# Moving the emptyings of v's second half one place up in VectorE's order

### Which function is being tuned?

```python
hn = rms_norm(x, norm_mix)
proj = hn @ w_in + b_in
q, k, v, o, ig, fg, cb, cc, cx = jnp.split(proj, SPLIT_POINTS, axis=-1)
...
log_i = ig.astype(jnp.float32)
log_f = jax.nn.log_sigmoid(fg.astype(jnp.float32))
h_m = mlstm_chunkwise(qf, kf, vf, log_i, log_f).reshape(b_sz, s_len, D_MLSTM)
y_m = (jax.nn.sigmoid(o.astype(jnp.float32)) * h_m).astype(x.dtype)
y_c = short_gated_conv(cb, cc, cx, conv_w)
x = x + jnp.concatenate([y_m, y_c], axis=-1) @ w_out
...
    b_cum = jnp.cumsum(lf, axis=-1)                 # in mlstm_chunkwise
    ...
        m_new = jnp.maximum(g_c + m_st, ml_c)
        decay = jnp.exp(g_c + m_st - m_new)
        w = jnp.exp(a_c - m_new[..., None])
```

### What does the change do?

The four emptyings of v's second half each stand one place earlier in VectorE's order. Tile 0 comes ahead of the row chain (before: behind its second scan), tile 1 behind the second scan (before: behind `rows[4]`), tile 2 behind `rows[4]` (before: behind `gate_o(1, 1)`), tile 3 behind `gate_o(1, 1)` (before: behind `gate_o(1, 2)`). No instruction is added or removed, and no other engine's program changes.

```diff
--- before.py
+++ after.py
@@ -1443,6 +1443,7 @@
                 gate_o(1, 0)
 
                 step = S_("row_step")
+                v_evac(1, (0,))
                 dve.wait_ge(S_("soft_step"), 3 * b + 3)
                 dve.scalar_tensor_tensor(out=rows[7][:, :], in0=RB[0:H, :], scalar=0.0, in1=rows[6][:, :],
                                          op0=ALU.min, op1=ALU.subtract).then_inc(step, 1)
@@ -1453,7 +1454,7 @@
 
                 dve.tensor_tensor_scan(rows[1][:, :], rows[7][:, :], SC[0:H, :], mp[:, 0:1], ALU.add, ALU.max
                                        ).then_inc(step, 1)
-                v_evac(1, (0,))
+                v_evac(1, (1,))
                 dve.wait_ge(step, 7 * b + 4)
                 dve.tensor_tensor(rows[2][:, :], SC[0:H, :], rows[0][:, :], ALU.subtract
                                   ).then_inc(S_("rows_a_ready"), 1)
@@ -1471,7 +1472,7 @@
                 dve.tensor_tensor(rows[4][:, :].rearrange("h (c t) -> h c t", c=CT),
                                   rows[2][:, :].rearrange("h (c t) -> h c t", c=CT),
                                   r_end.broadcast_to([H, CT, P]), ALU.add).then_inc(S_("rows_w_ready"), 1)
-                v_evac(1, (1,))
+                v_evac(1, (2,))
                 dve.wait_ge(S_("decay_ready"), b + 1)
                 idb = ident[0:H, 0:H].unsqueeze(1).broadcast_to([H, CT, H])
                 dve.tensor_tensor(dg[:, 0], dm[:].unsqueeze(2).broadcast_to([H, CT, H]), idb, ALU.mult
@@ -1481,9 +1482,8 @@
                 dve.wait_ge(step, 7 * b + 7)
                 dve.sem_inc(S_("diag_ready"), 1)
                 gate_o(1, 1)
-                v_evac(1, (2,))
+                v_evac(1, (3,))
                 gate_o(1, 2)
-                v_evac(1, (3,))
                 gate_o(1, 3)
                 dve.wait_ge(S_("cols_done"), b + 1)
                 dve.tensor_copy(cols[:], STA[:, 0, 0:5 * CT * H]).then_inc(S_("cols_ready"), 1)
```

### What did one profiled run look like?

How to read it: one execution, slowest core, us unless ns; L and a number is a source line. 1 busy time by engine, 2 the same in 40 slices (tenths; PEclk the granted TensorE clock), 3 DMA queues, 4 the chain that set the end, 5 groups by cost and what they waited for, 6 DMA issues and landing times.

```text
span 2065.7 us, 29853 instructions
## 1 busy us (share of the span) xinstructions
PE 1986.2 (96%) x11060; PEld 1593.5 (77%) x11060; DVE 741.6 (36%) x1752; ACT 324.5 (16%) x756; POOL 556.4 (27%) x593
## 2 busy tenths in 40 slices
PE   6999999999999999999999699999999999999996
PEld 5888658888578885688875588888888888888884
DVE  3165435554353653346541422222222222222222
ACT  1011110111100211102111012221121112221120
POOL 5123021131040330212310133333333333333332
PEclk9999999999999999999999699999999999999998
DMA  3521412122312125121112688888988888888983
GB/s 146 211 80 64 173 72 83 64 80 107 138 64 80 62 79 186 62 79 66 62 51 93 232 305 318 319 329 322 339 331 328 318 320 320 319 323 333 344 320 119
DMA packets 76274, 394.56 MB, mean 191 GB/s; under 512 B 10579, under 2 KB 10836, under 8 KB 44320
## 3 DMA queue, kind: packets, MB, share of 16 engines
q1 hardware_dynamic: 45456, 291.43, 38.6%
q0 software_dynamic: 25984, 85.28, 10.7%
q10 hardware_dynamic: 4752, 16.80, 2.0%
HBM read 333.38 MB, written 60.10 MB: 190 GB/s over the span
## 4 chain that ended last, share of the span: by engine, by line
PE 93%; DVE 2%; issue 2%; POOL 1%; ACT 1%; DMA 0%; DVEq 0%; POOLq 0%; ACTq 0%
PE ps_proj L461 23%; PE ps_proj L630 11%; PE ps_proj L473 9%; PE ps_proj L682 7%; PE ps_proj L684 7%; PE ps_state L702 5%; PE ps_num L702 5%; PE ps_scores L684 3%; PE ps_rows L684 3%; PE ps_scores L682 3%; PE ps_rows L682 3%; PE ps_num L707 3%; PE ps_num L665 1%; PE ps_state L500 1%; PE ps_rows L588 1%
## 5 line engine op out<-in xcount | busy, mean ns | idle before, releaser
L473 PE MATMUL ps_proj<-ww,hnT 128*128 128x256 f32 (+1 forms) x1024 | 226.8, 382 | 4.4 <-DVE vx L1423 4.3
L682 PE MATMUL ps_proj<-hnT,wo 128*128 128x160 f32 x1024 | 226.9, 303 | 0.7 <-ACT hnT L845 0.7
L630 PE MATMUL ps_proj<-wo,yT 128*128 128x512 f32 x512 | 224.1, 593 | 0.0
L684 PE MATMUL ps_proj<-hnT,wo 128*128 128x160 f32 x1024 | 223.5, 300 | 0.0
L473 PEld LDWEIGHTS ps_proj<-ww,hnT 128*128 128x128 f32 x1024 | 193.3, 190 | 35.6 <-DVE vx L1423 7.3
L630 PEld LDWEIGHTS ps_proj<-wo,yT 128*128 128x128 f32 x512 | 96.0, 190 | 112.6 <-issue 112.4
L682 PEld LDWEIGHTS ps_proj<-hnT,wo 128*128 128x128 f32 x1024 | 166.7, 191 | 13.9 <-issue 13.9
L684 PEld LDWEIGHTS ps_proj<-hnT,wo 128*128 128x128 f32 x1024 | 167.7, 191 | 0.0
L461 PE MATMUL ps_proj<-hnT,ww 128*128 128x256 f32 x640 | 154.6, 385 | 1.4 <-DVE hnT L1146 1.0
L461 PEld LDWEIGHTS ps_proj<-hnT,ww 128*128 128x128 f32 x640 | 120.0, 192 | 20.3 <-issue 2.5
L1706 DVE TENSOR_TENSOR kT<-qT,ps_proj 128x160 f32<-128x160 f32 x64 | 17.7, 317 | 297.0 <-ACT qT L857 297.0
(11 more groups left out here) (307 smaller groups left out, 3157.0 us busy)
## 6 DMA issues: line engine op xcount, KB each, us to landing
wo<-in_w_gu SPq DMA_DIRECT2D x128, 1024.0 KB, 7.2
ww<-in_w_slots SPq DMA_DIRECT2D x52, 1024.0 KB, 4.9
og<-in_w_dn SPq DMA_DIRECT2D x32, 1024.0 KB, 5.6
vx<-in_w_dn SPq DMA_DIRECT2D x32, 1024.0 KB, 8.6
xin<-in_x SPq DMA_DIRECT2D x16, 512.0 KB, 5.0
hnT<-in_xT SPq DMA_DIRECT2D x8, 1024.0 KB, 9.0
xres<-in_x SPq DMA_DIRECT2D x16, 512.0 KB, 3.5
hn_rows<-hn ACTq DMA_DIRECT2D x16, 512.0 KB, 2.7
```

The lines of the kernel that those rows point to most:

```text
L473: mm = pe.matmul(PROJ[:, n % 2, 0:w], hnT[:, k, t * P:(t + 1) * P], slot_weights(slot, k, 0, w), start=(k == 0), stop=(k == KT - 1))
L630: mm = pe.matmul(PROJ[:, n % 2, :], yT[:, k, t * P:(t + 1) * P], wo[:, k, half * 512:(half + 1) * 512], start=(k == 0), stop=(k == KT - 1))
L682: pe.matmul(GU[m][:, 0:CAP], wo[:, kt, m * P:(m + 1) * P], xT[:, kt, :], start=(kt == 0), stop=(kt == KT - 1), skip_group_check=True)
L684: mm = pe.matmul(GU[m][:, CAP:2 * CAP], wo[:, kt, FF + m * P:FF + (m + 1) * P], xT[:, kt, :], start=False, stop=(kt == KT - 1), skip_group ...
```

### What were the times without the change?

| | |
|---|---|
| median of 3 runs | 2068.16 us (2067.43 to 2068.41) |
| the profiled execution's own time | 2067.49 us |
| its span in the profile | 2065.7 us |
| TensorE (PE) busy | 1986.2 us, 96% |
| VectorE (DVE) busy | 741.6 us, 36% |
| ScalarE (ACT) busy | 324.5 us, 16% |
| GpSimd (POOL) busy | 556.4 us, 27% |
| share of the chain that ended last | PE 93%, DVE 2%, issue 2% |
| mean granted TensorE clock | 0.981 |

### What was predicted before the run?

The prediction took TensorE to set the end, waiting on VectorE's emptyings of two PSUM banks in v's second half. Four batches at 1.4 to 1.48 us gave 5.6 to 5.9 us less: 2062.4 us, range 2061.0 to 2064.9 us.

### Faster or slower?

Change in run time: -0.33%.

The changed kernel takes 2059.88 us (median of 6 runs, 2059.28 to 2061.57), the kernel before in the same series 2067.80 us (6 runs, 2066.90 to 2068.64). The ratio is 0.9967 with a 95% interval of 0.9957 to 0.9977: faster, by 6.8 us (4.8 to 8.9 us) by the ratio and by 7.9 us by the medians.

The account below looks back on a forecast made before the run.

Parts of the forecast that it names:

- The releases, one by one: Second half of v: tile 0's emptying frees the third tile's bank at 399.86 us; later emptyings end before TensorE asks.
- The term that was mis-sized: TensorE in v's second half: 1.4 to 1.48 us lost per batch, so 5.6 to 5.9 us less over four.
- The range: Whole kernel: 2061.0 to 2064.9 us around a predicted 2062.4 us.
- The price: VectorE's row chain: starts some 0.35 us later because tile 0's emptying now stands ahead of it.
- the prediction's way to end slower: Delayed row chain releases column transposes and first chunk: 4 x 0.35 us added, 2069.6 us; slower had chance 0.02.
- VectorE's backlog: VectorE ahead of the first chunk: 1.33 us idle at 417.04 us lets it follow TensorE by nearly the whole gain.

Follow-up runs that it names:

- The repetition: The change run again without any edit, against the kernel before: 2060.26 us against 2066.86 us, ratio 0.9971 (0.9959 to 0.9983).

### Why the direction was right and the range missed

**Why the kernel became faster.** TensorE stood still in v's second half because its two PSUM banks were emptied late: the emptyings stood in VectorE's order behind its row chain (the serial work on the gates' rows), and GpSimd's work beside it made that chain longer. With the emptyings one place up it runs there without a gap: from the gates' transposes to the columns' transposes it takes 16.51 us in every batch, where it took 18.00, 17.97, 18.01 and 18.29 us. That is 6.23 us over four batches, and 6.4 us against a second trace of the kernel before. The ratio of the whole, 0.9967 (0.9957 to 0.9977), says 6.8 us. In batch 1 no part of the gain was given back behind the stretch: the offset between the two traces stays at 2.74 to 2.75 us from the columns' transposes to the last matmuls of the output projection.

**The releases, one by one (right).** The prediction had tile 0's emptying (an emptying is VectorE's copy out of the PSUM bank) release TensorE's third tile and tile 1's the fourth, with tile 2's needed by the conv product that follows. With only tile 0 moved, nothing was won in this stretch (72.44 us in sum, like before): the wait went over to the fourth tile. With tiles 0 and 1 moved, 2.2 us of the 6.2 us were still missing, and the conv product waited. With tiles 0, 1 and 2 moved and tile 3 left in its old place, the stretch again took 16.51 us in every batch: tile 3's move does no work.

**The term that was mis-sized (wrong).** The sum of the prediction is one term, "1.4 to 1.48 us a batch, four times", read from batch 1 alone. Measured: 1.49, 1.46, 1.50 and 1.78 us, so 6.2 us instead of 5.6 to 5.9 us. This explains 0.3 to 0.6 us of the miss and no more: 2068.16 us less 6.2 us is 2061.9 us, which still lies in the predicted range. The other 2.0 us down to the measured 2059.88 us lie outside the term (see "The range").

One batch in four differs, and the trace of before shows how. In its last batch VectorE's first scan began 0.01 us ahead of GpSimd's first sum instead of behind it. The scan took 1.21 us, as it does alone, and the sum 2.26 us instead of 1.27 us. The later sums then hit other links of the row chain: the small step L1469 (4x4 numbers) took 1.18 us instead of 0.15 us. So there it was tile 1's emptying that came too late, where the prediction had counted all four waits as tile 0's (VectorE, GpSimd, then TensorE):

```profile
959.14 1.21 DVE L1451 TENSOR_TENSOR_SCAN x<-cmask,hn 4x512 f32<-4x512 f32 x1
...
964.59 1.18 DVE L1469 TENSOR_TENSOR dm<-x,mp 4x4 f32<-4x4 f32 x1
965.70 0.67 DVE L1471 TENSOR_TENSOR hn<-x 4x512 f32<-4x512 f32 x1
966.30 0.41 DVE L1423 TENSOR_TENSOR vx<-ps_proj,bias 128x256 f32<-128x256 f32 x1
```

```profile
959.15 2.26 POOL L964 TENSOR_TENSOR xres<-ww 128x512 f32<-128x512 f32 x1 [63.63 <-DMA ww<-in_w_slots]
```

```profile
966.76 3.72 PE L473 MATMUL ps_proj<-ww,hnT 128*128 128x256 f32 x16 [1.14 <-DVE vx L1423]
```

It is not always the last batch: in a second trace of the same kernel the scan came first in the third batch (18.30 us), and the fourth took 17.94 us. The view of waits gives 4.3 us in four waits for all batches; it names the idle time of the matmuls alone, and the stretch is the better measure of what a wait costs.

**The price (its start right, its end wrong).** The row chain was to start 0.35 us later, and the emptyings behind its links were reckoned 0.35 us later with it. It starts 0.36 us later (4.87 instead of 4.51 us behind the gates' transposes in batch 1), but the making of `rows[4]` near its end (L1471, with the change L1472) comes 11.55 us behind them where it came at 11.53 us. The first scan took 1.81 instead of 2.14 us: it had been waiting for GpSimd's first sum, and the emptying went into that wait. So the prediction's way to end slower, that the later chain sets the pace and 1.4 us are added, did not come about. With the change, batch 1 (GpSimd, then VectorE):

```profile
399.14 1.27 POOL L964 TENSOR_TENSOR xres<-ww 128x512 f32<-128x512 f32 x1 [64.24 <-DVE vx L1423]
```

```profile
399.50 0.13 DVE L1450 COPY mp<-mp 4x1 f32<-4x1 f32 x1
399.66 1.81 DVE L1452 TENSOR_TENSOR_SCAN x<-cmask,hn 4x512 f32<-4x512 f32 x1
```

**The cause that the prediction did not name.** The prediction put the late emptying down to its place behind the scans alone. It had a second cause: GpSimd's weight sums, which ran beside the row chain and stretched it. With the old order on VectorE, and only these sums started later, the first scan took 1.21 us in all four batches, and the stretch 67.50 us in sum. That is 4.8 of the 6.2 us, without moving an emptying; the old order alone, with no sums beside it, cost the other 1.5 us. The two changes remove the same stall, so their gains overlap; both together were not run.

**VectorE's backlog (right).** VectorE was to follow the earlier TensorE by using up its 1.33 us of idle time ahead of the first chunk. In batch 1 that fell to 0.18 us, so little of it is left for a further gain.

**The range (wrong).** Its lower end, 2061.0 us, left too little room for scatter outside the stretch. Two traces of the unchanged kernel differ there by 1.7 us and two of the changed one by 2.4 us, and the kernel before, over 28 runs, spans 2060.06 to 2068.79 us. Over all eight traces, of six kernels, the time outside the stretch runs from 1989.2 to 1995.0 us. The medians' 7.9 us are 6.2 to 6.4 us of shown gain; the remaining 1.5 to 1.7 us fit this scatter, but no trace places them, so their cause stays open. The repetition gave 6.6 us by its medians. Between runs of the same mean granted clock the two kernels' average times differ by 7.4 us at 0.981 (15 runs of the kernel before, 5 of the change) and by 6.3 us at 0.984 (11 and 3).

Part of the scatter is the clock behind the batch borders. At the third border, with a mean granted clock of 0.82 over the 16 us from its first matmul (the kernel before), the time between the third batch's columns and the fourth's gates was 261.42 us; with 0.90 (a second trace of the change) it was 260.30 us. By the Trainium skill ("TensorE: Matmul & The Clock Gate", section "HAM oscillation") idle gaps make TensorE resume at its lower clock; the traces agree, with 3.8 to 4.2 us of idle time ahead of these borders and a granted clock of 0.50 to 0.62 over the first 3 us behind them.

### What carries over to other kernels?

When a consumer empties a few buffers in turn between links of its own chain, check every release against the time at which the producer asks for it: moving only the one that the profile names moves the wait to the next. Ask also what else slows the chain in front of the late release, since another engine's work beside it can be most of the stall. And read a repeated stage in every repetition: the saving in one of four was 20% off here. Scatter elsewhere in the kernel, up to 2.4 us between two traces of one kernel, was over a third of the gain.

### What did the hardware show that was not expected?

GpSimd's tensor operations held some of VectorE's instructions until they had ended, even a very small one. In batch 1 before, the scan (two SBUF inputs) began at 400.61 us, 0.21 us behind GpSimd's first sum, and ended 1.08 us after that sum's end (401.67 us); alone it takes 1.21 us. A copy of 4x4 numbers took 1.22 us beside GpSimd and 0.15 us alone. Not every copy was held: with the change, one of 4x1 numbers took 0.13 us in the middle of GpSimd's first sum (399.50 us). In return GpSimd's second sum took 1.96 us instead of 1.27 us while the scan ran. Tile 0's emptying (one input from PSUM, one from SBUF) took 0.39 us with and without GpSimd, and the second scan, which reads PSUM too, took 1.24 us either way. This agrees with the Trainium skill, "SBUF — State Buffer", section "Who interferes with whom": a VectorE instruction with two SBUF inputs, or a copy in a two-port mode, and a GpSimd instruction that reads SBUF exclude each other for a whole instruction, while one with a single SBUF input outside these modes is not held. Batch 3 of the kernel before agrees for the other direction: there the scan came first, and GpSimd's sum was held. In which mode the two copies ran, no trace shows.
